# Four boundaries between phases of a two-block kernel rearranged, with the last expert unit taken up tile by tile

**Trace summary.** The page is one execution under the profiler, slowest core; times in us unless marked ns, Lnnn a source line. Parts: engine busy times, 40 slices in busy tenths (PEclk is TensorE's granted clock), DMA queues, the critical chain, the costliest instruction groups (busy, mean ns, idle before and its releaser), DMA issues. The chain is left out here.

```text
span 2894.7 us, 38658 instructions
## 1 busy us (share of the span) xinstructions
PE 2777.7 (96%) x14178; PEld 2407.4 (83%) x14178; DVE 1827.8 (63%) x3297; ACT 1226.1 (42%) x2185; POOL 735.2 (25%) x486
## 2 busy tenths in 40 slices
PE   7999999999999999998999999899999989999998
PEld 5789678799999999997888888788778768888887
DVE  5435643479979998567787888645935554444442
ACT  4434642333237777233333333367436643222222
POOL 0013310024323343455232332044343430000000
PEclk9999999999999999999999999999999989999999
DMA  3202212444457999999999999577375341222231
GB/s 132 87 33 73 68 64 96 160 153 138 123 174 263 361 344 343 340 392 359 351 361 352 361 361 352 189 213 228 132 219 146 99 156 52 102 101 101 87 113 69
DMA packets 273357, 568.13 MB, mean 196 GB/s; under 512 B 46049, under 2 KB 162657, under 8 KB 263617
## 3 DMA queue, kind: packets, MB, share of 16 engines
q1 hardware_dynamic: 232960, 422.11, 43.1%
q0 software_dynamic: 36864, 134.23, 11.9%
q10 hardware_dynamic: 3392, 9.96, 1.0%
HBM read 482.18 MB, written 84.02 MB: 196 GB/s over the span
## 5 line engine op out<-in xcount | busy, mean ns | idle before, releaser
L44 PE MATMUL gla_to_pe_ps<-hh,pe_uh 128*128 128x384 f32 x1024 | 349.3, 341 | 10.5 <-issue 7.2
L46 PE MATMUL gla_to_pe_ps<-hh,pe_ul 128*128 128x384 f32 x1024 | 343.7, 336 | 0.0
L45 PE MATMUL gla_to_pe_ps<-hl,pe_uh 128*128 128x384 f32 x1024 | 343.5, 335 | 0.0
L44 PE MATMUL gla_to_pe_ps<-pe_vh,pe_whi 128*128 128x512 f32 x768 | 300.1, 391 | 7.3 <-DVE pe_vl L1874 7.3
L45 PE MATMUL gla_to_pe_ps<-pe_vl,pe_whi 128*128 128x512 f32 x768 | 299.8, 390 | 0.0
L46 PE MATMUL gla_to_pe_ps<-pe_vh,pe_wlo 128*128 128x512 f32 x768 | 299.6, 390 | 0.0
L1699 POOL DMA_INDIRECT pe_gu<-in_u_rows,pe_urow x128 | 198.1, 1548 | 275.0 <-DVE pe_gu L1835 262.9
L1709 POOL DMA_INDIRECT pe_gv<-in_v_w,pe_vrow x128 | 159.1, 1243 | 332.1 <-DVE pe_acc L1844 307.7
L44 PEld LDWEIGHTS gla_to_pe_ps<-hh,pe_uh 128*128 128x128 f32 x1024 | 193.5, 189 | 12.4 <-issue 11.7
L1642 ACT ACTIVATE pe_whi<-pe_hw 128x768 fp32r<-128x768 f32 x64 | 54.2, 847 | 337.9 <-PE gla_to_pe_ps L46 290.4
L45 PEld LDWEIGHTS gla_to_pe_ps<-hl,pe_uh 128*128 128x128 f32 x1024 | 193.7, 189 | 0.3
(11 more groups left out here) (605 smaller groups left out, 6842.3 us busy)
## 6 DMA issues: line engine op xcount, KB each, us to landing
pe_first_u<-in_u_w SPq DMA_DIRECT2D x128, 512.0 KB, 6.1
pe_v_raw<-in_v_w SPq DMA_DIRECT2D x128, 512.0 KB, 8.1
hidden_scratch<-pe_hs SPq DMA_DIRECT2D x64, 384.0 KB, 7.1
gate_scratch<-pe_stage SPq DMA_DIRECT2D x48, 512.0 KB, 10.4
pe_hw<-hidden_scratch SPq DMA_DIRECT2D x64, 384.0 KB, 4.8
pe_gate<-gate_scratch SPq DMA_DIRECT2D x64, 384.0 KB, 5.6
gf_raw<-in_gdn_w SPq DMA_DIRECT2D x16, 1024.0 KB, 6.9
sc_first_raw<-in_sc_w SPq DMA_DIRECT2D x16, 1024.0 KB, 4.9
```

The costliest lines, as they stand in the source:

```text
L44: pe.matmul(out, lh, rh, start=start, stop=False)
L45: pe.matmul(out, lh, rl, start=False, stop=False)
L46: return pe.matmul(out, ll, rh, start=False, stop=stop)
```

**Starting point.**

| what | value |
|---|---|
| median time of 3 runs | 2892.72 us (2890.3 to 2894.27) |
| profiled execution, its own time | 2896.44 us |
| its span in the trace | 2894.7 us |
| PE busy | 2777.7 us (96% of the span) |
| DVE, ACT, POOL busy | 1827.8, 1226.1, 735.2 us |
| granted TensorE clock, mean over the span | 0.988 |

**Computes.**

```python
h = rmsnorm(x, norm_mix_g)
o_a = gated_linear_attention(h)          # 4 heads, chunks of 64, a decay from a rank-16 projection
o_b = sliding_window_attention(h)        # 16 query heads on 4 key heads, window 128, with sinks
x = x + (sigmoid(gate_a) * (o_a @ w_a) + sigmoid(gate_b) * (o_b @ w_b)) @ w_out
x = x + peer_layer(rmsnorm(x, norm_ffn_g))   # 16,384 experts, 16 of each of 8 heads
# second block
for i in range(2):                       # i = 0: gated delta rule; i = 1: short convolution
    y = mixer_i(rms_norm(x, pre_norm_w[i]))
    x = x + rms_norm(y, post_norm_w[i])
```

**Modification.** It touches four boundaries.

- Start: the square roots' table is loaded ahead; the four squares and roots come before the first split of a tile; the first two token tiles' part of the rank-16 product is made inside the norm's phase, the rest behind it; the four products that make the decays stand inside the first query projection.
- Window attention, projection to attention: projections are dealt out differently among the heads, the second gate's first half is made before the barrier and its second half after the first scores; later gates are dealt out over fewer turns of the loop.
- Experts to the delta layer: the last expert unit takes the tiles in the order 2, 0, 1. The adding, norming and transposing of the last tiles are reordered, POOL and ACT split the delta layer's first weights, and the logits and one of the first projection's two column groups are made for tiles 2 and 3 ahead of the barrier; tiles 0 and 1 follow behind it.
- Delta layer to its output projection: two weight slabs (not one) are split on POOL and multiplied ahead; the last head is scaled on ACT in halves and no longer on DVE.

The PSUM tensor is now one for the whole program. The core of the diff:

```diff
+    def rates(self, pe, ps, hh, hl, half):
+        at = slice(half * 2 * P, (half + 1) * 2 * P)
+        for k in range(KD):
+            last = mm3(pe, ps[:, 2, at], (self.gh[:, k, :], self.gl[:, k, :]), (hh[:, k, at], hl[:, k, at]), k == 0, k == KD - 1)
+        last.then_inc(self.glr_mm, 1)
...
+    def steps(self, pe, ps, hh, hl, f, ks):
+        wh, wl = ((self.wh, self.wl), (self.wh1, self.wl1))[f]
+        for k in ks:
+            last = mm3(pe, ps[:, SWA_GATE, :], (wh[:, k, :], wl[:, k, :]), (hh[:, k, :], hl[:, k, :]), k == 0, k == KD - 1)
+        return last
...
+    def logits(self, pe, ps, hh, hl, toks, first, count):
+        for k in range(first, first + count):
+            last = mm3(pe, ps[:, 7, toks], (self.bah[:, k, :], self.bal[:, k, :]), (hh[:, k, toks], hl[:, k, toks]), k == 0, k == KD - 1)
+        return last
+
+    def steps(self, pe, ps, hh, hl, toks, first, count):
+        for s in range(first, first + count):
+            g, k = s // KD, s % KD
+            last = mm3(pe, ps[:, g, toks], (self.wh[:, k, g * P:(g + 1) * P], self.wl[:, k, g * P:(g + 1) * P]),
+                       (hh[:, k, toks], hl[:, k, toks]), k == 0, k == KD - 1)
+        return last
...
+                act.activation(unit[:], unit[:], ACT.Sqrt)
+                for n in range(NT):
+                    act.wait_ge(x_in[n], 16)
+                    act.activation(hl[:, :, rows(n)], x[:, n, :].rearrange("p (k c) -> p k c", c=P), ACT.Square,
+                                   accum_out=ss[:, n:n + 1]).then_inc(squared, 1)
+                    act.wait_ge(mean_ok, n + 1)
+                    act.activation(rt[:, n:n + 1], ms[:, n:n + 1], ACT.Sqrt).then_inc(root_ok, 1)
+                act.wait_ge(first.glr_in, 16)
+                act.wait_ge(first.zeroed, 1)
+                act.activation(first.gh[:, :, 0:GLA_R], first.glr[:], ACT.Copy).then_inc(first.glr_hi, 1)
+                for n in range(NT):
+                    act.wait_ge(turned, n + 1)
+                    act.activation(hh[:, :, rows(n)], by_k(n), ACT.Copy).then_inc(hi_ok, 1)
+                act.wait_ge(first.raw_in, 16)
+                act.activation(first.wh[:, :, 0:2 * GLA_DK], first.raw[:, :, 0:2 * GLA_DK], ACT.Copy).then_inc(first.w_hi, 1)
 
...
+                pe.wait_ge(first.glr_lo, 1)
+                pe.wait_ge(lo_ok, 2)
+                first.rates(pe, ps, hh, hl, 0)
...
+                def rates_up():
+                    pe.wait_ge(glr_sb, 1)
+                    pe.wait_ge(gk_in, 16)
+                    for h in range(GLA_H):
+                        last = pe.matmul(ps[:, 4 + h, :], gk2[:, h * P:(h + 1) * P], glrT[:], start=True, stop=True)
+                    last.then_inc(gk_ok, 1)
+
+                first.rates(pe, ps, hh, hl, 1)
...
                         for k in range(KD):
+                            if isinstance(h, int) and h == 0 and bank == 0 and k == 2:
+                                rates_up()
                             last = mm3(pe, ps[:, bank, :], (wh[:, k, col:col + P], wl[:, k, col:col + P]),
                                        (hh[:, k, :], hl[:, k, :]), k == 0, k == KD - 1)
                         last.then_inc(sem, 1)
...
+                project(0, range(NT))
                 for h in heads:
-                    if h + 1 < SWA_KV:
-                        project(h + 1)
+                    if h == 0:
+                        project(1, range(NT))
+                        project(2, range(1))
+                    elif h == 1:
+                        project(2, range(1, NT))
+                    elif h == 2:
+                        project(3, range(NT))
                     else:
                         pe.wait_ge(gates.w_lo, 1)
-                        for k in range(KD):
-                            last = mm3(pe, ps[:, SWA_GATE, :], (gates.wh[:, k, :], gates.wl[:, k, :]), (hh[:, k, :], hl[:, k, :]),
-                                       k == 0, k == KD - 1)
-                        last.then_inc(gates.gate_mm, 1)
+                        gates.steps(pe, ps, hh, hl, 0, range(KD)).then_inc(gates.gate_mm, 1)
+                        pe.wait_ge(gates.w_lo, 2)
+                        pe.wait_ge(gates.gate_ok, 1)
+                        gates.steps(pe, ps, hh, hl, 1, range(1))
                     pe.wait_ge(dup, h + 1)
                     after(pe, qk_sb, h)
                     for j in range(3):
                         for n in range(NT):
                             last = pe.transpose(ps[:, 4 + j, n * P:(n + 1) * P], flat(qk[:, n, 2 * j:2 * j + 2, :]), ident[:])
                     last.then_inc(turned, 1)
...
                 score(1)
+                first.steps(pe, ps, hh, hl, 1, range(KD // 2, KD)).then_inc(gate_mm, 1)
                 for i in range(KD):
-                    if i == KD // 2:
+                    if i == KD // 4:
                         score(2)
                     next(ahead)
                 for u in range(U):
                     h, n, b = u // NT, u % NT, u % 2
                     pe.wait_ge(p_ok, u + 1)
+                    if u == 1:
+                        pe.wait_ge(gate_ok, 3)
...
-                    next(ahead, None)
+                    if u % 3 != 2:
+                        next(ahead, None)
...
+def lead_in_both(pe, ps, src, first, tiles):
+
+    pe.wait_ge(first.w_hi, 2)
+    pe.wait_ge(first.w_lo, 2)
+    for k, (wh, wl) in enumerate(((first.wh, first.wl), (first.wh1, first.wl1))):
+        for n in tiles:
+            rows = slice(n * P, (n + 1) * P)
+            for half in range(2):
+                cols = slice(half * D // 2, (half + 1) * D // 2)
+                mm3(pe, ps[:, 2 * n + half, :], (src[0][:, k, rows], src[1][:, k, rows]), (wh[:, cols], wl[:, cols]), k == 0, False)
...
-        ORDER, BANKS = [ND] + list(range(ND)), [2, 4, 6, 0]
+        ORDER, BANKS, TURN = [ND, 2, 0, 1], [2, 0, 4, 6], [2, 0, 4, 2]
+        BACK = slice(T // 2, T)
 
         def rows(m):
...
+                def high(m):
+                    act.wait_ge(back, m + 1)
+                    act.activation(hh[:, :, rows(m)], by_k(m), ACT.Copy).then_inc(hi_ok, 1)
+
+                square(0)
+                root(0)
+                square(1)
+                root(1)
+                square(2)
+                high(0)
+                root(2)
+                high(1)
+                square(3)
+                root(3)
+                act.wait_ge(nxt.raw_in, 16)
+                act.wait_ge(fin, 2 * ND)
+                act.activation(nxt.wh[:], nxt.raw[:], ACT.Copy).then_inc(nxt.w_hi, 1)
+                high(2)
+                high(3)
 
...
+                pool.wait_ge(nxt.w_hi, 1)
+                pool.wait_ge(nxt.ba_lo, 1)
+                pool.tensor_tensor(nxt.wl[:], nxt.raw[:], nxt.wh[:].bitcast(F32), ALU.subtract).then_inc(nxt.w_lo, 1)
...
+                def low(m):
+                    dve.wait_ge(hi_ok, m + 1)
+                    dve.tensor_tensor(hl[:, :, rows(m)], by_k(m), hh[:, :, rows(m)].bitcast(F32), ALU.subtract).then_inc(lo_ok, 1)
+
+                mean(0)
+                add(1)
+                norm(0)
+                mean(1)
+                add(2)
+                norm(1)
+                add(3)
+                mean(2)
+                low(0)
+                norm(2)
+                low(1)
+                mean(3)
+                norm(3)
+                low(2)
+                low(3)
...
-                        for o in range(2 * ND):
+                        for turn_now, o in enumerate((4, 5, 0, 1, 2, 3) if end else range(2 * ND)):
...
                                 last.then_inc(fin, 1)
+                            if end and turn_now == 4:
+                                turn(0)
                         if not end:
...
+                def turn(m):
+                    pe.wait_ge(normed, m + 1)
+                    if m == 3:
+                        pe.wait_ge(lo_ok, 1)
+                    for k in range(KD):
+                        last = pe.transpose(ps[:, TURN[m] + k // 4, k % 4 * P:(k % 4 + 1) * P], xn[m % 2][:, k * P:(k + 1) * P], ident[:])
+                    last.then_inc(back, 1)
+
                 pair_loop(pe, weighed)
-                for m in range(NT):
-                    pe.wait_ge(normed, m + 1)
-                    for k in range(KD):
-                        last = pe.transpose(ps[:, BANKS[m] + k // 4, k % 4 * P:(k % 4 + 1) * P], xn[m % 2][:, k * P:(k + 1) * P], ident[:])
-                    last.then_inc(back, 1)
+                turn(1)
+                turn(2)
+                pe.wait_ge(lo_ok, 2)
+                pe.wait_ge(added, NT)
+                pe.wait_ge(nxt.ba_hi, 1)
+                pe.wait_ge(nxt.ba_lo, 1)
+                nxt.logits(pe, ps, hh, hl, BACK, 0, 5)
+                turn(3)
+                nxt.logits(pe, ps, hh, hl, BACK, 5, KD - 5)
+                pe.wait_ge(nxt.w_hi, 1)
+                pe.wait_ge(nxt.w_lo, 1)
+                nxt.steps(pe, ps, hh, hl, BACK, 0, KD)
...
 
```

(94 more changed lines are left out.)

270 lines of the change are left out of this document (131 added, 139 removed).

**Forecast.** TensorE was taken to bound the kernel, busy 2777.7 of 2894.7 us. Four boundary gains (6 to 7, 4, 7 to 8, 3 us) made about 21 us, less 3 us for returning waits: 2875 us, 2866 to 2885 in 8 of 10.

**After the run.** The edit hardly moved the run time (+0.17%).

The changed kernel takes 2896.61 us (median of 20 runs), the kernel before 2893.06 us (median of 20 runs beside them). The ratio is 1.0017, 95% interval 1.001 to 1.0025: slower by 0.17%, where 0.6% less time was forecast. The spans of the profiled executions are 2895.5 and 2894.7 us.

The account below looks back on a forecast made before the run.

Parts of the forecast that it names:

- the 3 us for waits that come back later: Taken off the sum of about 21 us: boundary gains partly return as waits in the logits' row transfers and attention loop.
- Start, forecast 6 to 7 us: Before the first projection: PE's waits of 3.4 and 2.4 us go, part of the rank product fills the norm's idle time.
- Window attention, forecast 4 us: Gate work fills PE's waits of 4.0 us for normed heads and 3.0 us for the second gate's split; gain 4 us.
- The fear that the loop would show its own waits: Attention loop: with fewer fillers behind the boundary, some of its own waits may show; gain there put at 4 us.
- Experts' end, forecast 7 to 8 us: Behind the experts: barrier 2 to 3 us earlier, half the logits and a quarter of the first projection done by then.
- Exit, forecast 3 us of gain: Delta layer's end: lead over 3 us later, barrier about 1 us later, 12 products fewer save 3 to 5 us.
- The later lead: Delta layer's end: the lead also needs a second slab from POOL, low part 2.36 us, so starts over 3 us later.
- The way to the other side that was named: Attention loop waits for softmax on each of 16 turns, POOL's passes delay the delta layer: 2900 us; slower given 0.02.
- POOL's extra passes holding up others: Part of the 2900 us case: POOL's extra passes hold up the delta layer's last low parts.

**Why the prediction was wrong.**

The prediction added four gains at boundaries to 21 us, took off 3 us for waits that would come back later, and forecast 2875 us. Measured were 2896.61 us against 2893.06 us, ratio 1.0017. The three boundaries ahead of the delta layer gave about what was forecast for them, 19.3 us for 17 to 19, though partly by luck, as the start gave less and the window attention more. The delta layer took all of it back, and the fourth boundary, at its exit, lost time.

The step that failed is the 3 us for waits that come back later. It was drawn from row transfers of the logits and from the attention loop, and left out a reordering inside the delta layer's value half (the second half of its projections), where the change makes ACT split the next weights earlier and lets POOL start its low part at ACT's first tap of the convolution. **This is the main cause of the lost gain.** In that half DVE paces the work with a triangular elimination whose steps have both operands in SBUF. Four of POOL's passes of 4.6 to 5.0 us now met such a step in full, where one had done so before. A step that takes 0.7 us alone then took 5.0 us and ended only when the pass had. The elimination rose from 42.8 to 52.8 us, PE's wait for values from 6.7 to 12.9 us, and 8.3 us of lead went. With the old order put back alone the kernel took 2884.24 us; with POOL held until DVE's own first tap, 2885.33 us; with POOL's pass cut to half its width, 2888.62 us. All three stand against 2896.61 us, in the order of the time that the elimination took (37.7, 41.2, 43.8 us), though the first two times are too close to be told apart. The Trainium skill, page "SBUF — State Buffer", section "SBUF: two separate sides", says that DVE and GpSimd share one pair of ports, an exclusive lock that whichever starts first holds for the whole instruction, and that a DVE instruction with two SBUF inputs competes for it with a GpSimd one that reads SBUF. The traces agree: the stalled steps have two SBUF inputs, while six taps, which read PSUM, took 4.02 us beside a pass of 4.86 us.

Point by point, the rest:

- Start, forecast 6 to 7 us: 13.9 us ahead at the first query product, of which the decay products, now inside that projection, took 4.75 us back, and waits of 1.0 and 1.2 us in the first head part of the rest. 4.2 us were left at the layer's end, so the term was over-sized; what took the remainder was not tried.
- Window attention, forecast 4 us: 9.9 us (4.2 to 14.1 ahead). The fear that the loop would show its own waits did not come true; its longest wait in the stretch from 250 to 400 us is the 2.6 us for the merge's weights, the same as before. Under-sized by more than half.
- Experts' end, forecast 7 to 8 us: 5.5 us at the first squares (13.8 to 19.3 ahead), so the mechanism held. Then 6.6 us went by the last key head. The cause is 12 products that the change puts ahead of the row transposes (small transposes of the decay rows into columns): the rows had landed, and the columns, on which the decays and the next squares hang, waited for PE. From the first squares to the last key head it was 122.7 us before and 129.2 in the changed kernel (126.7 to 127.2 in four others with these products), and 122.4 and 120.9 us in the two kernels without them.
- Exit, forecast 3 us of gain: a loss of 5.3 us from the last value head to the short convolution's second weights, 4.2 us of it behind the last `gb_rc` products of the layer's recurrence. The later lead was foreseen, over 3 us, and came 3.4 us later. The barrier was to come about 1 us later and came 3.8 us later, 76.1 us for 72.3 behind the `gb_rc` products. Most of it is the same stall, now beside POOL's added pass and its next one: two small DVE instructions that lead to the scaling of the last heads took 1.87 and 2.28 us for 0.83 and 0.17, and with the old exit put back (one slab split ahead, both last heads scaled on DVE) they took 0.83 and 0.17 us again and the barrier came at 71.8 us. Behind the barrier the 12 products saved gave nothing, 107.1 us for 106.7, because PE then waits 2.9 us for the fourth weight slab, for which it had not waited before. Yet the old exit put back alone moved no median (2896.64 us), and from the last value head on it took 348.2 us, the changed kernel 348.7 and the kernel before 343.4. So the stall is shown and a gain from undoing the exit is not; the rest of the loss is open.
- The way to the other side that was named (softmax waits in the attention loop) was not it; POOL's extra passes holding up others was the right kind of thing at the wrong place.

With the order of the splits, the exit and the products ahead of the row transposes undone and all else of the change kept, the kernel took 2876.65 us, ratio 0.9933 (0.9918 to 0.9949). That is near the 2875 us forecast, but made up otherwise: 6.7 us of it stand in the value half (83.0 us for 89.7), where none was forecast, and the exit gives none. The splits' order is worth 12.4 us alone. The exit and the products ahead of the rows are together worth 7.6 us once the order is right, by one trace of each all of it ahead of the last value head and so the products', and 0.0 and 2.4 us by the medians when undone singly on top of the wrong order. That the stalls hid the products' part is the likely reading, not a separate test.

**What to carry to other kernels.**

When a change moves a POOL pass, look at what DVE does in that very stretch, not at POOL's own slack: place the pass beside DVE instructions that read PSUM, and release it by DVE's progress and not by another engine's. A lead won at a boundary counts only at the next event that a third engine paces; follow the lead from event to event. Before work is put ahead of a barrier or of a transpose, ask which transfer or chain becomes the next bound: work that fills no wait delays the chain behind it.

**What the runs showed of the hardware.**

- A DVE tensor-by-tensor step of 0.69 us stood for 5.00 us beside a POOL pass of 5.04 us and for 2.78 us beside one of 2.82 us, and ended 0.56 and 0.55 us after it. The stall follows the pass, not the size of the step.
- Tiny instructions stand as long: one with two SBUF inputs of 128x16 took 1.87 us for 0.83, and a tensor-by-scalar one with a single SBUF input of 128x16 took 2.28 us for 0.17, ending at 2341.59 us, POOL's pass at 2341.56. The pair stands so in all five kernels in which POOL splits two slabs there, and in none of the three in which it splits one.
- POOL waits too, but only for the step in progress: the passes that began within such a step took 4.93 us (2044.20, the step ended at 2044.68) and 5.04 us (2059.89, the step ended at 2060.45), the one that began at the end of a step (2029.80) 4.62 us.
- 256-column products start 0.12 us apart, 512-column ones 0.23 us: cutting a product into token halves cost about 0.01 us each at full clock.
- The granted clock fell to 0.76 between 1874 and 1888 us in the changed kernel although PE had instructions for 13.33 of 14 us. They were products of one, 128 and 8 columns behind a pause of 0.97 us, with some 12 of 512 columns among them.
